# The last two expert tiles by token half, and the final weight's product ahead of the root

## What was changed

In the last group of four tiles, TensorE waits ahead of the third tile also for the high and low part of the fourth. Then it does both tiles for half 0 and signals, and both tiles for half 1 and signals. Before, the third tile went through both halves and the fourth was ordered by half. In the norm, VectorE multiplies `x2` in place by the final weight in four pieces, each after its squares have been taken, and after the root scales by one column; before, one operation after the root did both products.

```diff
                 for e in range(4):
                     n = i * 8 + (L_V + 4 * j + e)
                     pe.wait_ge(sem("hi_ready"), n + 1)
-                    starts, ends = first and e == 0, last and e == 3
-                    if ends:
-                        pe.wait_ge(sem("lo_ready"), n + 1)
+                    starts = first and e == 0
+                    if last and e == 2:
+                        pe.wait_ge(sem("hi_ready"), n + 2)
+                        pe.wait_ge(sem("lo_ready"), n + 2)
                         for tb in range(2):
-                            v_block(tb, hi_parts + lo_parts, e, c, False, True).then_inc(sem("v_done"), 1)
-                        continue
+                            v_block(tb, hi_parts + lo_parts, e, c, False, False)
+                            v_block(tb, hi_parts + lo_parts, e + 1, c, False, True).then_inc(sem("v_done"), 1)
+                        break
                     for tb in (1, 0):
...
                 for q in range(4):
                     c = slice(q * 512, (q + 1) * 512)
                     tt(x2[:, tb, c], x2[:, tb, c], x1t[:, tb, c], ALU.add).then_inc(sem("x2_ready"), 1)
-                dve.wait_ge(sem("ss_ready"), 4 * tb + 4 + past("ss_ready"))
+                for q in range(4):
+                    c = slice(q * 512, (q + 1) * 512)
+                    dve.wait_ge(sem("ss_ready"), 4 * tb + q + 1 + past("ss_ready"))
+                    st.mark(tt(x2[:, tb, c], x2[:, tb, c], fnwb[:, c], ALU.mult))
+                st.settle()
                 link(dve.tensor_reduce(rstd[:, tb:tb + 1], ss[:, tb, :], AX, ALU.add))
                 dve.sem_inc(sem("ss_sum"), 1)
                 dve.wait_ge(sem("rstd_ready"), tb + 1 + past("rstd_ready"))
                 link(dve.reciprocal(rstd[:, tb:tb + 1], rstd[:, tb:tb + 1]))
                 for half in range(2):
                     c = slice(half * (D // 2), (half + 1) * (D // 2))
-                    stt(x2[:, tb, c], x2[:, tb, c], rstd[:, tb:tb + 1], fnwb[:, c], ALU.mult, ALU.mult
-                        ).then_inc(sem("y_ready"), 1)
+                    ts(x2[:, tb, c], x2[:, tb, c], rstd[:, tb:tb + 1], None, ALU.mult).then_inc(sem("y_ready"), 1)
```

## The computation

```python
def rmsnorm(x, w):
    xf = x.astype(jnp.float32)
    y = xf * lax.rsqrt(jnp.mean(xf * xf, axis=-1, keepdims=True) + EPS)
    return (y * w.astype(jnp.float32)).astype(x.dtype)

# peer(): per token and head, the top 16 of 128^2 experts
a = jnp.einsum('td,thkd->thk', xb, u_tab[eid])
coef = (gate * jax.nn.gelu(a.astype(jnp.float32), approximate=False)).astype(xb.dtype)
out = jnp.einsum('thk,thkd->td', coef, v_tab[eid])

# layer(), trunk()
x = x + g2 * peer(hf, peer_w_q, peer_sub_keys, peer_u, peer_v)
y = rmsnorm(x, final_norm_w)
```

## The kernel as it stood

| | |
|---|---|
| time, median of 3 runs (lowest, highest) | 2645.21 us (2643.8, 2650.35) |
| span of the profiled execution | 2640.2 us |
| TensorE matmul busy | 2379.6 us (90%) |
| TensorE weight load busy | 2007.2 us (76%) |
| VectorE busy | 1539.5 us (58%) |
| ScalarE busy | 1055.5 us (40%) |
| matmuls of L517 on the chain that ended last | 76% of the span |

### Its profile

One profiled execution on the slowest core, in us unless ns is written; L12 is line 12 of the kernel. 1 busy time (PEld: TensorE's weight loads), 2 busy tenths in 40 slices (PEclk: granted clock), 3 DMA queues, 4 the chain that ended last, 5 costly groups with the idle time before them and its releaser, 6 DMA issues.

```text
span 2640.2 us, 37271 instructions
## 1 busy us (share of the span) xinstructions
PE 2379.6 (90%) x14199; PEld 2007.2 (76%) x14199; DVE 1539.5 (58%) x2017; ACT 1055.5 (40%) x1276; POOL 202.1 (8%) x147
## 2 busy tenths in 40 slices
PE   6589999488756959999999998999999999999997
PEld 2189999356544959888888887888888888888885
DVE  0276766444317657767777666645555555555555
ACT  1156778111102333354555544444433333333333
POOL 0000000266512000000000022000000000000000
PEclk8789999699967989999999999999999999999998
DMA  9645544288754644466677778865666666666662
GB/s 377 254 143 175 181 168 159 87 310 321 297 193 191 225 158 168 140 201 213 198 229 255 259 278 319 307 211 196 231 242 235 230 235 238 238 231 233 233 231 105
DMA packets 135238, 587.10 MB, mean 222 GB/s; under 512 B 11708, under 2 KB 61252, under 8 KB 75368
## 3 DMA queue, kind: packets, MB, share of 16 engines
q1 hardware_dynamic: 124928, 530.43, 56.3%
q0 software_dynamic: 10224, 55.51, 5.8%
HBM read 540.08 MB, written 45.80 MB: 222 GB/s over the span
## 4 chain that ended last, share of the span: by engine, by line
PE 79%; DMA 8%; DVE 7%; issue 2%; ACT 1%; POOL 1%; SPq 1%; DVEq 0%; ACTq 0%; POOLq 0%
PE ps L517 76%; DVE sb L1363 5%; DMA a_dram<-sb 3%; DMA sb<-in_w_ada 3%; PE ps L552 2%; DVE sb L1366 1%; DVE sb L1369 1%; SPq L441 1%; DMA sb<-rows_dram 0%; POOL sb L2086 0%; PE ps L520 0%; POOL sb L2181 0%; DMA sb<-in_state_gdn 0%; ACT sb L1346 0%; PE ps L904 0%
## 5 line engine op out<-in xcount | busy, mean ns | idle before, releaser
L517 PE MATMUL ps<-sb,sb 128*128 128x512 f32 (+5 forms) x13130 | 2236.4, 332 | 176.4 <-DVE sb L1363 100.5
L517 PEld LDWEIGHTS ps<-sb,sb 128*128 128x128 f32 x13130 | 1963.1, 192 | 494.0 <-issue 156.7
L1363 DVE TENSOR_TENSOR sb<-sb,sb 128x2048 fp32r<-128x2048 f32 (+13 forms) x616 | 1047.7, 1718 | 431.7 <-ACT sb L1071 404.5
L1071 ACT CAST sb<-sb 128x2048 fp32r<-128x2048 f32 x340 | 648.0, 1906 | 528.7 <-PE ps L517 528.5
L1363 DVE TENSOR_TENSOR sb<-sb,ps 128x256 f32<-128x256 f32 (+3 forms) x193 | 93.9, 491 | 315.3 <-ACT sb L1283 126.3
L1283 ACT COPY sb<-ps 128x256 f32<-128x256 f32 x128 | 47.8, 374 | 381.4 <-PE ps L517 381.4
L552 PE MATMUL ps<-sb,sb 128*32 128x512 f32 x768 | 117.7, 708 | 35.2 <-DMA sb<-in_w_ada 23.8
L2086 POOL TENSOR_TENSOR sb<-sb,sb 128x1024 f32<-128x1024 f32 (+2 forms) x61 | 121.4, 2006 | 71.3 <-PE ps L517 39.7
L1363 DVE TENSOR_TENSOR sb<-ps,sb 128x256 f32<-128x256 f32 (+7 forms) x54 | 18.8, 379 | 165.5 <-PE ps L517 159.7
L1369 DVE SCALAR_TENSOR_TENSOR sb<-sb,sb,sb 128x288 f32<-128x288 f32 (+3 forms) x192 | 86.8, 476 | 21.8 <-DMA sb<-v_dram 4.3
L552 PEld LDWEIGHTS ps<-sb,sb 128*32 128x32 f32 x768 | 18.5, 119 | 83.4 <-DMA sb<-in_w_ada 52.8
(11 more groups left out here) (163 smaller groups left out, 595.8 us busy)
## 6 DMA issues: line engine op xcount, KB each, us to landing
sb<-in_peer_u SPq DMA_DIRECT2D x128, 1024.0 KB, 5.1
sb<-in_peer_v SPq DMA_DIRECT2D x128, 1024.0 KB, 5.2
sb<-in_w_ada SPq DMA_DIRECT2D x96, 1024.0 KB, 7.8
sb<-in_w_in SPq DMA_DIRECT2D x52, 1024.0 KB, 4.8
sb<-in_w_out SPq DMA_DIRECT2D x16, 1024.0 KB, 4.9
sb<-in_w_q SPq DMA_DIRECT2D x16, 1024.0 KB, 4.8
a_dram<-sb SPq DMA_DIRECT2D x128, 128.0 KB, 5.2
g_dram<-sb SPq DMA_DIRECT2D x8, 2048.0 KB, 12.5
```

Source lines behind the costliest of these rows:

```text
L517: return pe.matmul(out, l, r, start=start, stop=stop)
L1071: act.copy(whi[:, slot % 2], wring[:, slot]).then_inc(sem("hi_ready"), 1)
L1363: return dve.tensor_tensor(out, x, y, op)
```

## Measured

The edit hardly moved the run time (+0.19%).

The changed kernel takes 2649.15 us (median of 20 runs; one of them, of 6048.43 us, was disturbed and is left out of the comparison; the median of the other 19 is 2648.23), the kernel before 2643.39 us (median of 20 runs). The ratio is 1.0019, 95% interval [1.0010, 1.0028]: slower by 5.0 us, between 2.6 and 7.4. That is within 0.3%, but clear of zero. The profiled execution of the changed kernel has a span of 2643.3 us.

A forecast was written before the change was run, and what follows sets the result against it. It took TensorE to bound the kernel, and the handover from TensorE to the last norm to bound the end; 1.4 - 0.5 + 1.1 = +2.0 us gave 2647.0 us, range 2643.0 to 2651.5.

The forecast's parts named there:

- What bounds the end: Kernel end: hangs on when half 0 is handed over and on VectorE's two norms, not on TensorE's end.
- The gap: TensorE ahead of the second last tile: stands still about 4.3 us, from about 2609.2 to the subtraction's end at 2613.54.
- two tiles of half 0 in 5.6 us: TensorE after its standstill: 24 matmuls for half 0 take 5.6 us, to about 2619.2.
- +1.4: Handover of half 0 to the last norm: comes 1.4 us later, not 2.8 us earlier.
- The sum, predicted +2.0: Whole change: handover 1.4, norm of half 0 -0.5 and half 1 +1.1 give +2.0 us.
- a lower clock as the way to a slower kernel: TensorE's last 48 matmuls: 1.2 GHz throughout, 22.5 us, end near 2636, about 2656 us; slower in all 0.07.
- -0.5 us for half 0: VectorE's norm of half 0: 0.7 us added by products, up to 1.2 saved in scaling, so -0.5.
- +1.1 for half 1: VectorE's norm of half 1: +1.7 without a table load, less 0.6 for the first scaled piece, so +1.1 us.
- +0.7 for the products: Norm of half 0: four products of 2.5 us partly hide waits of 0.82 and about 1.0, so add 0.7.
- -1.2 for the scaling: Norm of half 0: scaling of 2.48 us becomes a scale by one column, saving up to 1.2 us.
- The estimate of 0.6 to 1.24 us "a half": Norm's scale by one column without a second tensor: 0.6 to 1.24 us, estimated from short forms of 275 to 414 ns.
- The forecast of no measurable change: Whole kernel: 2647.0 us, range 2643.0 to 2651.5, with chance 0.90 of lying within 0.3%.

## Afterwards

### Why the prediction was right in its direction and small in its size

Half 0 is tokens 0 to 127 and half 1 the other 128; the handover is the moment at which VectorE starts the norm of half 0. The kernel became slower by 0.19% (5.0 us, interval 2.6 to 7.4), and the main cause is the place of the wait. TensorE asks for the last tile's high and low part before it begins the second last tile, although the last cast can only start when the third last tile is done. It stands still for 4.40 us, and runs its first matmuls after that at a granted clock of 0.50, which costs 1.6 us more; the new order takes only 2.8 us of that back, so the handover comes 3.2 us later. The rewritten norm adds another 0.6 us. With the same order by token half but the waits put directly ahead of the matmuls that read those parts, the gap and the low clock were gone, and the stretch from the last cast to the end took 28.7 us instead of 34.7 (30.9 in the kernel before). These stretches are from one trace of each kernel; timed, that kernel had a ratio of 0.9992 to the one before (0.9977 to 1.0008), and the changed one 1.0019 (1.0010 to 1.0028).

- **What bounds the end.** The prediction took the end to hang on when half 0 reaches VectorE and on VectorE's two norms in a row, not on TensorE's end. Right: after the change TensorE ends at 2625.8 us, while VectorE takes half 1 only at 2629.88, when it is through with half 0.
- **The gap.** About 4.3 us was predicted, from the end of the third last tile to the end of the last subtraction; 4.40 was measured, with the 0.14 us from there to the first matmul.
- **The step that was mis-sized: two tiles of half 0 in 5.6 us.** This term took the 0.235 us a matmul of an unbroken stream for a stream that starts behind a gap. The 24 matmuls took 7.23 us, since the granted clock was 0.50 (1.2 GHz) for the first 3 us. The handover moved by +3.2 us instead of +1.4: 1.6 of the missing 1.8 us are these slow matmuls, and the rest is the 0.14 us ahead of the first of them and 0.12 us from the last to VectorE, both left out. The sum, predicted +2.0, is +3.8 in the trace. The prediction did name a lower clock as the way to a slower kernel, but only as an extreme, all 48 matmuls at 1.2 GHz and 2656 us; what happened, a part of them slow, was left out of the sum. Its 2656 is also a little high: with TensorE's end at 2636, the 13.4 us that the second norm and the stores took after the change and the 5.0 us between span and time, it comes to about 2654.5. With the two early waits alone added to the old order, the clock fell as well, so the order isn't what lowers it.
- **The norm.** -0.5 us for half 0 and +1.1 for half 1 were predicted; -0.47 and +1.08 were measured. For half 0 two small errors cancel: +0.7 for the products and -1.2 for the scaling were predicted, and +0.6 and -1.1 came. The estimate of 0.6 to 1.24 us "a half" gives the saving of up to 1.2 only if it is meant for a piece of 1024 columns, two to a token half, and the sum took its low end; such a piece took 0.75 us alone and 1.42 for two. With the norm rewritten alone the end took 31.5 us for 30.9. Moving the product ahead of the root removes nothing: it adds two-tensor operations (2.5 us a half) and makes the scaling shorter by 1.06 us, and only in half 0 is there a table load for the added work to hide; in half 1 it hides the 0.82 us for the squares alone. In the last half the second finished piece comes 0.67 us behind the first instead of 1.20, but the stretch from the first to the end is 4.45 us in both kernels, and 4.41 to 4.47 in the four others, so that gain doesn't reach the end.
- **The total.** 2647.0 was predicted and 2649.15 measured, inside the range and within 0.3%. The forecast of no measurable change doesn't hold, though: over 20 runs each the slowdown is clear of zero, and the predicted +2.0 us lies under the interval. Part of the nearness to 2649 is luck: the 2.0 us were added to 2645.21, the median of three runs of the kernel before, which is 2643.39 over twenty.

### What to carry to other kernels

When tiles are reordered so that one output finishes early, put each wait directly ahead of the first instruction that reads what it guards, and ask which buffer that producer is itself waiting for: here two buffers tie the last cast to the end of the third last tile, and the second last tile's matmuls of the same half covered the wait once it stood behind them. Price a gap in TensorE at more than its length: look in the same trace for a gap of that length and read the granted clock behind it. Work moved ahead of a long-latency step gains only where that step's wait is really there; here one half had it and the other didn't.

### What the runs showed of the hardware

The clock fell in a gap of 4.40 us in each of the three kernels that had it (the whole change, its order with the old norm, and the two early waits added to the old order), and its cost differed between them: 1.6, 1.6 and 2.6 us of slower matmuls, with a mean granted clock over nearly the whole gap of 0.96, 0.99 and 0.84. The kernel before already had a comparable gap elsewhere, of 4.11 us, which shows that the clock falls in such a gap and how long it stays low (TensorE's timeline and windows of the kernel before):

```profile
1084.73 23.79 PE L517 MATMUL ps<-sb,sb 128*128 128x128 f32 x132 [4.11 <-DVEq L1790]
```

```profile
1078.00:1080.60 2.60, 2.60 (x20) 2.29 (x18) 2.42 (x14) 0.00 (x0) 0.00 (x0) 1.00 0.00 0
1080.70:1084.70 4.00, 0.00 (x0) 0.00 (x0) 3.28 (x18) 2.12 (x2) 0.00 (x0) 0.86 0.01 4
1084.80:1086.00 1.20, 1.20 (x6) 1.20 (x7) 1.20 (x1) 0.00 (x0) 0.00 (x0) 0.50 0.00 0
...
1088.00:1090.00 2.00, 2.00 (x11) 2.00 (x11) 1.97 (x2) 0.00 (x0) 0.00 (x0) 0.50 0.93 279
```

Full clock before the gap, 0.50 from its end to 1090, over 5 us of work. Half of that, about 2.6 us, would have been an estimate of the price; it can't be read there outright, as these are other matmuls, whose pace varies at full clock too (10, 16 and 14 of them in windows of 2 us behind it). The Trainium skill, page "TensorE: Matmul & The Clock Gate", section "The HAM clock gate (the "warmup" mystery)", says that "the default state is throttled, and activity releases the throttle"; the traces agree, in that the clock fell while TensorE stood still for 4.40 us and rose after 3.0 to 5.4 us of work. Windows that lie on one side of such a step show only the levels 0.50 and 1.00.

VectorE scaled 1024 float32 columns by one column in 0.75 us, and two such pieces in 1.42 us, where the operation with a second tensor took 2.48 for two. The Trainium skill, page "VectorE: DVE Perf Modes", section "What auto-detection actually checks", says that an operation whose only tensor source and whose destination lie in SBUF can take a two-port mode at double rate; the ratio of 0.57 here agrees with that, plus a fixed part for each instruction.

ScalarE's table load in the changed kernel ran while VectorE was still multiplying, ahead of the reduction that the root waits for (load 2626.14 to 2627.42, reduction at 2627.77): the load doesn't wait for the root's input.
